# Product with v on one Trainium2 core: activations as the loaded operand, v streamed in 512 columns, sums kept in six PSUM banks

### What is the reference?

```python
def peer(h, w_q, sub_k1, sub_k2, emb_u, emb_v):
    # y = sum_h sum_i g_hi v_e gelu(u_e . x), over 16384 experts, 16 of them for each of 8 heads
    ...
    def block(args):
        xb, eb, gb = args
        act = jax.nn.gelu(jnp.einsum('nd,nhkd->nhk', xb, emb_u[eb]), approximate=False) * gb
        return jnp.einsum('nhk,nhkd->nd', act, emb_v[eb])
    ...
# in trunk:
    ffn = peer(hf, ...)
    x = layer_norm(ALPHA * x + gate2 * ffn, p['ln_g'][l, 1], p['ln_b'][l, 1])
```

### What does the change do?

`output` loads the activations (128 experts by 128 tokens of one tile) as weights and streams v in halves of 512 columns: for each slot, three token tiles, two halves and three split products, so 18 matmuls, 72 in a turn where there were 96 of 384 columns. The sums come out as tokens by features and stay in banks 2 to 7 through all turns. It waits for each slot's operands alone and reports each slot. The fourth tile's sums (`acc`) move from PSUM to SBUF. `Y` and VectorE's additions to it are gone, and `add_y` becomes `picked_rows`. The closing stage reads banks 2 to 7 and `acc` directly, without transposes. The diff is cut to its core.

```diff
@@ -519,10 +519,9 @@
             return sp, pe, act, dve, lambda e: None
 
 
-        def stage_close(l, which, w_o=None, yT=None, turner=None):
+        def stage_close(l, which, w_o=None, turner=None):
             A = Arena(arena_buf, arena_w)
-            if yT is not None:
-                y_sample = A(D, at=KC * ND)
+            y_picked, y_sample = A(D), A(D)
             gate = A(2, D)
             lng, lnb = A(D), A(D)
             z = A(2, 512)
@@ -531,7 +530,7 @@
             rows_in, z_ready, var_ready, std_ready, coef_ready, x_std, x_gained = (mark(*s) for s in (
                 ("gate_rows_in", 64), ("out_gated", 2 * NT), ("var_ready", NT), ("std_ready", NT), ("norm_coef", NT),
                 ("x_standard", NT), ("x_gained", NT)))
-            tps = mark("y_tok_ps", NT - 1) if yT is not None else None
+            folded = mark("y_sample_folded", 1) if w_o is None else None
             out_rows = RowProduct(2, reserve(8)) if w_o is not None else None
             here = len(stages)
             y0 = (l * 6 + (5 if which else 2)) * D
@@ -557,18 +556,9 @@
                                 e.wait_ge(*z_ready(t - 2))
                         out_rows.group(e, hT, lambda t: (5 * g + t) % 8, bank_free)
                 else:
-                    for t, np_ in TILES:
-                        if t == 4:
-                            e.wait_ge(*z_ready(2))
-                        if t == PICK:
-                            continue
-                        if t > PICK:
-                            for g in range(2):
-                                mm = e.matmul(ps[0:np_, 2 * (t % 4) + g, :], K["fold"], y_sample[:, g * 512:(g + 1) * 512], start=True, stop=True)
-                        else:
-                            for k in range(KC):
-                                mm = transpose(e, ps[0:np_, 2 * (t % 4) + k // 4, (k % 4) * P:(k % 4 + 1) * P], yT[:, k, cols(t, np_)])
-                        mm.then_inc(tps.sem, 1)
+                    for g in range(2):
+                        mm = e.matmul(ps[0:NS_TOK, g, :], K["fold"], y_sample[:, g * 512:(g + 1) * 512], start=True, stop=True)
+                    mm.then_inc(folded.sem, 1)
...
@@ -590,16 +580,20 @@
 
                 def residual(t, np_, g):
 
+                    c = slice(g * 512, (g + 1) * 512)
                     if w_o is not None:
                         out_rows.wait(e, g, t)
-                        b = (5 * g + t) % 8
+                        y = ps[0:np_, (5 * g + t) % 8, :]
+                    elif t < PICK:
+                        y = ps[0:np_, 2 + 2 * t + g, :]
+                    elif t == PICK:
+                        y = y_picked[:, c]
                     else:
-                        e.wait_ge(*tps(t + 1 - (t >= PICK)))
-                        b = 2 * (t % 4) + g
+                        e.wait_ge(*folded(1))
+                        y = ps[0:np_, g, :]
                     i = gated[0]
                     gated[0] += 1
-                    c = slice(g * 512, (g + 1) * 512)
-                    e.tensor_tensor(z[0:np_, i % 2], ps[0:np_, b, :], gate[0:np_, t // 4, c], ALU.mult).then_inc(z_ready.sem, 1)
+                    e.tensor_tensor(z[0:np_, i % 2], y, gate[0:np_, t // 4, c], ALU.mult).then_inc(z_ready.sem, 1)
                     e.wait_ge(*z_ready(i + 1))
                     D_(e.scalar_tensor_tensor(out=x[0:np_, t, c], in0=x[0:np_, t, c], scalar=ALPHA,
                                               in1=z[0:np_, i % 2], op0=ALU.mult, op1=ALU.add))
...
@@ -1486,9 +1480,8 @@
 
         def stage_experts(l, turner):
             A = Arena(arena_buf, pick_exp_w)
-            Y = A(KC, ND)
-            y_sample = A(D)
-            gel = [Y[:, 0], Y[:, 1], A(ND), A(ND)]
+            acc, y_sample = A(D), A(D)
+            gel = A(TPG, ND)
...
-            ACC, KEPT = 6, 2
-            acc = ps[:, ACC:ACC + 2, :].rearrange("p b n -> p (b n)")
             turns = NK // TPG
             base = reserve(turns * RING)
             n_slots = TPG * turns
             g_in = [mark(f"G_stored{v}", 16 * turns // 2) for v in range(2)]
-            h_ps, h_read, a_hi_done, a_done, y_ps, y_read = (mark(*s) for s in (
-                ("H_ps", n_slots), ("H_read", n_slots + 2), ("A_hi", n_slots), ("A_done", n_slots + 2),
-                ("Y_ps", KC * turns + 1), ("Y_read", (KC - KEPT) * turns + 2)))
+            h_ps, h_read, a_hi_done, a_done, y_ps = (mark(*s) for s in (
+                ("H_ps", n_slots), ("H_read", n_slots + 2), ("A_hi", n_slots), ("A_done", n_slots + 2), ("Y_ps", n_slots + TPG)))
...
@@ -1551,25 +1541,19 @@
                     mm.then_inc(h_ps.sem, 1)
 
                 def output(t):
-                    e.wait_ge(*v_lo(t * TPG + TPG))
-                    e.wait_ge(*a_done(t * TPG + (TPG + 2)))
                     whole = isinstance(t, int)
-                    for m in range(KC):
-                        if m >= KEPT:
-                            e.wait_ge(*y_read(t * (KC - KEPT) + (m - KEPT + 1)))
-                        rows = slice(m * P, (m + 1) * P)
-                        for tt in range(TPG):
-                            hi, lo = vR[:, tt, 0], vR[:, tt, 1]
-                            for n, (w, v) in enumerate(((hi, 0), (hi, 1), (lo, 0))):
-                                begins, ends = tt == 0 and n == 0, tt == TPG - 1 and n == 2
-                                if m < KEPT:
-                                    mm = e.matmul(ps[:, 2 + m, 0:ND], w[:, rows], aR[:, v, tt],
-                                                  start=(begins and whole and t == 0), stop=(ends and whole and t == turns - 1))
-                                else:
-                                    mm = e.matmul(ps[:, 4 + m % 2, 0:ND], w[:, rows], aR[:, v, tt], start=begins, stop=ends)
+                    for tt in range(TPG):
+                        e.wait_ge(*v_lo(t * TPG + (tt + 1)))
+                        e.wait_ge(*a_done(t * TPG + (tt + 3)))
+                        begins, ends = whole and t == 0 and tt == 0, whole and t == turns - 1 and tt == TPG - 1
+                        for i in range(PICK):
+                            for g in range(2):
+                                for n, (a, v) in enumerate(((0, 0), (0, 1), (1, 0))):
+                                    mm = e.matmul(ps[:, 2 + 2 * i + g, :], aR[:, a, tt, cols(i, P)], vR[:, tt, v, g * 512:(g + 1) * 512],
+                                                  start=(begins and n == 0), stop=(ends and n == 2))
                         mm.then_inc(y_ps.sem, 1)
 
-                e.sem_inc(y_ps.sem, 1)
+                e.sem_inc(y_ps.sem, TPG)
...
@@ -1630,8 +1614,8 @@
                     e.wait_ge(*h_ps(t * TPG + 2))
                     hi_part(t, 3)
                     gelu(t, 1)
-                    e.wait_ge(*y_ps(t * KC + 1))
                     for j in range(TPG, RING):
+                        e.wait_ge(*y_ps(t * TPG + (j - TPG + 1)))
                         hi_part(t, j)
...
-                def add_y(t, first=False):
+                def picked_rows(t, first=False):
                     if not first:
                         coefficients(t - 1)
-                    for m in range(KC):
-                        if m >= KEPT:
-                            e.wait_ge(*y_ps(t * KC + (m + 2)))
-                            e.tensor_tensor(Y[:, m], Y[:, m], ps[:, 4 + m % 2, 0:ND], ALU.add).then_inc(y_read.sem, 1)
-                        if m < TPG:
-                            if not first:
-                                accumulate(t - 1, m)
-                        else:
-                            dot(t, m - TPG)
+                        for j in range(TPG):
+                            accumulate(t - 1, j)
+                    for j in range(TPG):
+                        dot(t, j)
...
-                e.sem_inc(y_read.sem, 2)
...
                 e.wait_ge(*xrow_done(2))
-                e.memset(Y[:, KEPT:].rearrange("p k n -> p (k n)"), 0.0).then_inc(zeroed.sem, 1)
                 e.memset(acc, 0.0).then_inc(zeroed.sem, 1)
                 e.memset(y_sample, 0.0).then_inc(zeroed.sem, 1)
-                e.wait_ge(*zeroed(3))
+                e.wait_ge(*zeroed(2))
                 first_half(0, 0, 0)
                 second_half(0, 0, rows=False)
                 first_half(1, 0, 1)
-                add_y(0, first=True)
+                picked_rows(0, first=True)
                 second_half(1, 1)
...
                 second_half(turns - 1, 1, last=True)
-                add_y(turns - 1)
+                picked_rows(turns - 1)
                 accumulate(turns - 2, TPG)
                 dot(turns - 1, TPG)
-                for m in range(KEPT):
-                    e.tensor_copy(Y[:, m], ps[:, 2 + m, 0:ND])
                 coefficients(turns - 1)
                 for j in range(ROWS):
                     accumulate(turns - 1, j)
...
             stages.append(stage_experts(l, turner))
```

(27 more changed lines are left out.)

### What does the profiler show before the change?

One profiled execution on the slowest core, in us unless ns is written; L12 is line 12 of the kernel. 1 busy time (PEld: TensorE's weight loads), 2 busy tenths in 40 slices (PEclk: granted clock), 3 DMA queues, 4 the chain that ended last, 5 costly groups with the idle time before them and its releaser, 6 DMA issues.

```text
span 4610.0 us, 60346 instructions
## 1 busy us (share of the span) xinstructions
PE 3991.3 (87%) x19517; PEld 3146.9 (68%) x19517; DVE 3141.1 (68%) x6719; ACT 1366.9 (30%) x2253; POOL 1266.4 (27%) x1217
## 2 busy tenths in 40 slices
PE   8999678956999999999488858969669999999994
PEld 1454334446999999999346512434469999999994
DVE  0143656897788888888545512448877888888887
ACT  0120013357333333333112100023483333333331
POOL 0000011167233333433100000011492333344332
PEclk9999789979999999999779978989799999999997
DMA  9778684545898888887477656655448888888983
GB/s 318 258 250 263 214 290 160 172 171 205 292 307 306 310 306 310 306 310 266 144 249 228 201 176 182 217 185 196 157 175 290 302 311 304 310 305 306 309 300 127
DMA packets 494570, 1151.15 MB, mean 250 GB/s; under 512 B 45310, under 2 KB 268559, under 8 KB 491104
## 3 DMA queue, kind: packets, MB, share of 16 engines
q1 hardware_dynamic: 293330, 689.92, 43.9%
q0 software_dynamic: 95824, 350.11, 22.2%
q10 hardware_dynamic: 105296, 109.71, 7.1%
HBM read 952.47 MB, written 197.09 MB: 249 GB/s over the span
## 4 chain that ended last, share of the span: by engine, by line
PE 68%; DMA 9%; DVE 8%; ACT 4%; issue 4%; SPq 3%; POOL 2%; POOLq 1%; ACTq 0%; DVEq 0%
PE ps L1550 23%; PE ps L1569 17%; PE ps L1566 6%; PE ps L272 6%; DMA arena<-in_peer_uT 4%; PE ps L449 3%; DMA x<-in_peer_uT 2%; PE ps L251 2%; ACT arena L1468 2%; PE ps L2231 1%; POOL arena L1417 1%; PE ps L1991 1%; SPq L2216 1%; DVE arena L378 1%; SPq L2214 1%
## 5 line engine op out<-in xcount | busy, mean ns | idle before, releaser
L1550 PE MATMUL ps<-h_parts_d,u_parts_d 128*128 128x384 f32 x6144 | 1078.6, 335 | 10.9 <-issue 10.9
L1550 PEld LDWEIGHTS ps<-h_parts_d,u_parts_d 128*128 128x128 f32 x6144 | 1069.0, 188 | 11.5 <-issue 11.5
L1569 PE MATMUL ps<-a_parts_d,v_parts_d 128*128 128x384 f32 x4608 | 809.0, 334 | 0.0
L1569 PEld LDWEIGHTS ps<-a_parts_d,v_parts_d 128*128 128x128 f32 x4608 | 799.7, 188 | 0.0
L272 PE MATMUL ps<-ring,hT 128*128 128x512 f32 (+1 forms) x1344 | 603.9, 608 | 22.6 <-DMA ring<-in_gla_wo 11.5
L1605 ACT ACTIVATE v_parts_d<-ring 128x1024 fp32r<-128x1024 f32 x256 | 250.1, 1047 | 940.2 <-PE ps L1569 940.2
L272 PEld LDWEIGHTS ps<-ring,hT 128*128 128x128 f32 (+1 forms) x1344 | 242.1, 183 | 376.9 <-issue 371.3
L1673 POOL DMA_INDIRECT hT<-u_rows,arena x256 | 291.8, 1140 | 368.4 <-DVE hT L1725 324.4
L1673 POOL DMA_INDIRECT arena<-in_peer_v,arena x256 | 242.9, 949 | 542.1 <-DVE ps L1742 533.5
L1704 DVE TENSOR_TENSOR u_parts_d<-ring,u_parts_d 128x1024 fp32r<-128x1024 f32 x256 | 313.2, 1224 | 104.3 <-ACT u_parts_d L1603 103.6
L1673 POOL DMA_INDIRECT x<-in_peer_v,arena x64 | 224.1, 3501 | 430.8 <-DVE arena L1742 413.4
(11 more groups left out here) (279 smaller groups left out, 4592.1 us busy)
## 6 DMA issues: line engine op xcount, KB each, us to landing
ring<-in_peer_uT SPq DMA_DIRECT2D x256, 512.0 KB, 6.9
ring<-in_peer_v SPq DMA_DIRECT2D x256, 512.0 KB, 7.2
arena<-in_peer_uT SPq DMA_DIRECT2D x186, 512.0 KB, 5.6
u_rows<-arena SPq DMA_DIRECT2D x440, 128.0 KB, 4.1
ring<-in_ada_w SPq DMA_DIRECT2D x96, 512.0 KB, 4.6
gates_dense<-arena ACTq DMA_DIRECT2D x24, 2048.0 KB, 6.3
x<-gates_dense ACTq DMA_DIRECT2D x64, 768.0 KB, 13.5
u_rows<-arena SPq DMA_DIRECT2D x76, 512.0 KB, 6.3
```

The costliest lines, as they stand in the source:

```text
L1550: mm = e.matmul(ps[:, tt % 2, 0:ND], w[:, m], hR[:, v, k], start=(k == 0 and n == 0), stop=(k == KC - 1 and n == 2))
L1569: mm = e.matmul(ps[:, 4 + m % 2, 0:ND], w[:, rows], aR[:, v, tt], start=begins, stop=ends)
```

### How fast was the old version?

| what | value |
|---|---|
| time, median of 3 runs | 4614.83 us (4608.64 to 4619.37) |
| span of the profiled execution | 4610.0 us |
| TensorE (PE) busy | 3991.3 us, 87% of the span |
| weight loads (PEld) busy, beside PE | 3146.9 us, 68% |
| VectorE (DVE) busy | 3141.1 us, 68% |
| ScalarE (ACT) busy | 1366.9 us, 30% |
| DMA | 1151.15 MB, mean 250 GB/s |
| chain that ended last | PE 68%, of it L1550 23%, L1569 17%, L1566 6% |

### What did the forecast say?

TensorE was taken to set the pace of the 64 expert loop turns. 4614.8 - 23 (loops) - 24 (two ends about 22, start about 2) = 4567 us, 8 in 10 between 4520 and 4597.

### What happened to the run time?

The kernel now needs 0.91% less time.

The changed kernel takes 4572.32 us (median of 4 runs, 4569.47 to 4577.57) against 4617.1 us for the kernel before in the same comparison: a ratio of 0.9909, 95% interval 0.9895 to 0.9923, so 44.8 us less; the interval lies below 1, so the kernel is faster, by 0.9%. The profiled execution has a span of 4570.9 us, 39.1 us less than that of before.

The account below looks back on a forecast made before the run.

Parts of the forecast that it names:

- One product of 512 columns takes 226 ns, 13 above its columns: Expert loop's output: 72 products of 512 columns at 226 ns, 16.3 us a turn, against 96 at 173.2 ns, 16.6 us.
- The loops give 23 us: 64 turns of the two expert stages: fewer products save 0.36 us a turn, 23 us in all.
- VectorE's additions and the transposes lie off the path: Six VectorE additions dropped in each loop turn and the closing stage's transposes: removing them was to gain no time.
- Each end gives 11 us: Expert stage ends: TensorE's 4.12 us wait goes, VectorE's last sums come 10 to 12 us sooner; two ends about 22 us.
- Less to clear at the start gives 2 us: Start of the expert stages: less to clear was to save about 2 us.
- The price could be that of weight loads: Loop products: if 173 ns is for loading weights, 512 columns take 213 to 216 ns and the loop gives 70 to 80 us.
- a switch of bank could cost 241 ns a product: Loop output: bank switches or wider rows make products 241 ns; loop loses 46 us, total 4637 us; slower given 0.05.

### Why was the prediction right, and where its steps were not?

The time was right (4567 us forecast, 4572.32 measured), and so was the kind of gain: fewer products in the loop, shorter stage ends. The change gains for two reasons. The larger: at the end of an expert stage VectorE's last sums no longer run behind TensorE's last output, so that GpSimd's last fetch of rows could go sooner and the barrier opened 10.13 us sooner in each of the two layers, 20.3 us in all. The smaller, 14.1 us: TensorE sets the pace of the expert loop, and each product costs its columns and a fixed extra, so that 72 products of 512 columns are cheaper than 96 of 384. That the total came within 6 us of the forecast is in part luck: the steps added up to 47 us, all in the expert stages and their ends, where the traces show 34.3 us; the rest of the measured 44.8 us is not explained by any step.

- *One product of 512 columns takes 226 ns, 13 above its columns.* Right: 227.2 ns. With v cut into 256 columns a product took 119.9 ns, so 119.9, 173.2 and 227.2 ns for 256, 384 and 512 columns: 0.419 ns a column and about 12.6 ns on top, within 0.3 ns at all three widths. The Trainium skill (TensorE: Matmul & The Clock Gate, section Back-to-back issue gap) gives N/2.4 + 2.5 ns at the full clock as the spacing of an isolated product, without the load of its weights, 215.8 ns for 512 columns as an estimate from that page. For wide products in a stream the page calls this too high. The trace does not agree: the products here, each with new weights, took longer, 227.2 ns.
- *The loops give 23 us.* Mis-sized: the traces show 14 us. The turn fell by 0.25 us, from 33.27 to 33.02, and not by 0.36, since 1.2 ns more on each of 72 products are 0.09 us; and of 64 outputs the two last ones lie in the ends. 62 x 0.25 = 15.5 us, of which the start of the stages took 1.7 us back (below): read from the first product with u (`hidden`) to a stage's last pair of such slots, the loops are 7.62 and 6.45 us shorter.
- *VectorE's additions and the transposes lie off the path.* Right: in 800 us inside the loop VectorE's idle time grew from 115 to 185 us and TensorE had no idle time in either kernel. The closing stages kept their lengths: from the first load to the end they took 54.0 and 53.6 us before, 53.8 and 55.0 us after.
- *Each end gives 11 us, since TensorE's wait of 4.12 us goes and VectorE's last sums come sooner.* The size was right, 10.13 us, the path was not. VectorE's last sums did come 10.7 us sooner, but they do not end the stage. GpSimd does, 11.13 us after its last row fetch is free to go, and that fetch waits for an earlier sum of VectorE, the sample tokens' row of the last turn but one. In the kernel before this sum stood behind six additions that follow TensorE's output bank by bank; without them it comes 10.1 us sooner. With the changed kernel's output made to wait for all four slots again, the output ended 6.7 us later and the stage at the same moment (35.21 and 35.10 us after the start of the last pair of hidden slots, against 35.1; 4568.09 us): TensorE's wait costs nothing once VectorE is free of the output. With VectorE made to wait for the end of the last output on top of that, 9.2 and 9.4 us of the two ends came back and the time rose to 4581.9 us. With the sum moved ahead of four dot products in the changed kernel, the end came 2.4 us earlier and VectorE's own work became the last. In the kernel before, where VectorE was tied to the output, TensorE's wait did lie on the chain. What the tie alone costs no run shows: the changed kernel's output ends 24.9 us after the start of the last hidden pair, against 31.9 us with tie and wait, so an estimate from these two is that the tie without the wait would bring back some 2 of the 9 us, and that cutting either would have won most of the end.
- *Less to clear at the start gives 2 us.* No gain: from the first hidden product to the first output it was 26.9 and 26.4 us in the two layers before, 27.2 and 27.8 us after. TensorE has no idle time there, so the clearing ran beside it; the stretches differ in the mean granted clock, 0.93 and 0.95 before, 0.92 and 0.89 after. With v in quarters of 256 columns layer 1 had 26.4 us and 0.95 again, so the difference is not clearly the change's.
- *The price could be that of weight loads (the loop gives 70 to 80 us), or a switch of bank could cost 241 ns a product.* Neither: products of 256 columns came every 119.9 ns, so a load does not take 173, and 227.2 ns lies under the 231 ns at which the two forms are even.

The two expert stages account for 34.3 us; the medians differ by 44.8 us, the two profiled executions by 39.1. The rest of the program, which the diff hardly touches, took between 2413.7 and 2436.2 us in the six profiled executions, and the highest is that of the kernel before; with one trace of that kernel it stays open whether any of the rest is the change's.

### What carries over to other kernels?

Where TensorE fills a loop, the number of products counts beside their columns: the same columns in the widest moving operand save the fixed part of each product. Follow the chain of waits at a stage's end down to the instruction that opens the barrier, and look for the sums there that are tied to a bank-by-bank output without needing it. A wait that a trace shows on the busiest engine is worth something only if the chain passes through it: here 4 us of it could be put back for nothing once VectorE was free of the output, while in the kernel before the chain did pass through it. Where two waits stand in a row, cutting one can leave the other worth nothing.

### What did the runs show of the hardware that was not expected?

TensorE's granted clock fell in and after its 4.12 us without work. Windows of the changed kernel with the output made to wait for all four slots, before, in and after the wait in layer 0:

```profile
2173.00:2182.00 9.00, 9.00 (x52) 8.75 (x50) 4.85 (x6) 2.38 (x4) 4.34 (x4) 1.00 0.65 217
2182.20:2186.20 4.00, 0.00 (x0) 0.00 (x0) 2.76 (x6) 1.52 (x4) 0.94 (x1) 0.79 0.83 242
2186.40:2192.00 5.60, 5.60 (x15) 4.42 (x16) 5.28 (x5) 0.00 (x0) 3.49 (x3) 0.56 0.95 345
2192.00:2205.00 13.00, 13.00 (x59) 10.64 (x57) 12.20 (x17) 0.21 (x1) 4.27 (x3) 1.00 0.62 215
```

The clock column (PEclk, third from the right) goes from 1.00, which is 2.4 GHz, to a mean of 0.79 in the wait and 0.56 in the 5.6 us after it, most of them at 1.2 GHz, and back; 15 products were recorded there, where 227.2 ns each would give 24. In the changed kernel itself, whose output starts without a wait, the clock stays:

```profile
2179.30:2195.00 15.70, 15.70 (x71) 12.95 (x69) 14.08 (x20) 1.51 (x4) 7.09 (x6) 1.00 0.90 300
```

VectorE's product for the fourth tile in the closing stage now has two operands in SBUF, and was held while GpSimd's addition ran. The timeline of the changed kernel:

```profile
4542.27 2.34 POOL L549 TENSOR_TENSOR x<-x,arena 128x1024 f32<-128x1024 f32 x1 [4.96 <-DVE x L619]
4542.43 2.73 DVE L596 TENSOR_TENSOR arena<-arena 128x512 f32<-128x512 f32 x1
...
4545.92 0.69 DVE L596 TENSOR_TENSOR arena<-arena 128x512 f32<-128x512 f32 x1
```

In the kernel before, the product had an operand in PSUM:

```profile
4582.27 0.68 DVE L602 TENSOR_TENSOR arena<-ps,arena 128x512 f32<-128x512 f32 x1
4582.99 2.02 DVE L604 SCALAR_TENSOR_TENSOR x<-x,arena 128x512 f32<-128x512 f32 x1
```

There it took 0.68 us beside the same addition, and the next instruction, with both operands in SBUF, was held instead. So the hold is not new, it moved by one instruction: from this product to the next it is 3.49 us where it was 2.78. The Trainium skill (SBUF — State Buffer, section Who interferes with whom) says that a VectorE instruction with two SBUF inputs contends with a GpSimd instruction that reads SBUF. The trace agrees: 2.73 us beside the addition, 0.69 us without it.

GpSimd's row fetches became longer, from a mean of 0.949 to 1.464 us for v's rows and from 1.140 to 1.453 us for u's, with VectorE's sums and dots now back to back and `acc` in SBUF. It cost nothing, since these fetches are off the path in the loop, where TensorE has no idle time; what makes them longer was not tried.
